# A decoder block with attention, RWKV and experts: paired heads in the recurrence, and rows scattered into a fixed block per expert

## The diff under test

In the mix, heads of a pair use 64-row halves of the array (operands without zero halves), the order of products is changed so that halves alternate, and the norms are computed on 8 values per token, turned by TensorE, instead of on 512. In routing, each normalized row is scattered at once to slot `expert * 128 + rank` of `x_slots` (rows of rank 128 and more go aside); the area is zeroed during the mix. The table stage is gone: expert n always has block n, its rows are loaded directly, and what remains of the table is computed at the start of the experts; the 16 extra blocks stay for overflow and keep the old scatter and gather. The loop over tiles of TensorE in routing is unrolled.

```diff
...
+            xz = d["x_slots"].rearrange("(n p) (c j) -> n p c j", p=P, j=HD)
...
+                for k in range(6):
+                    sp.dma_start(xz[bass.ds((i - 2) * 6 + k, 1)], zeros).then_inc(t["x_zeroed"], 16)
+                for k in range(2):
+                    sp.dma_start(yz[bass.ds((i - 2) * 2 + (SURE + k), 1)], zeros).then_inc(t["x_zeroed"], 16)
...
+                act.activation(kp.rearrange("p c (e k) -> p (c e) k", e=2), kn8.unsqueeze(2).broadcast_to([P, HEADS, HD]), ACT.Sqrt).then_inc(s["rec"], 1)
...
-                v.wait_ge(s["ss"], j + 1)
-                v.tensor_scalar(kp[:, :, :], wide_ps(0), 1e-24, None, ALU.max).then_inc(s["rn"], 1)
+                v.wait_ge(s["ss"], 2 * j + 1)
+                v.tensor_scalar(kn8, bank[0][:, 0:HEADS], 1e-24, None, ALU.max).then_inc(s["rn"], 1)
+                v.wait_ge(s["rn"], 3 * j + 1)
+                v.reciprocal(kn8, kn8).then_inc(s["rn"], 1)
...
-                link(v.reciprocal(kp[:, :, :], kp[:, :, :]))
-                v.tensor_tensor(kk[:, :, :], kk[:, :, :], kp[:, :, :], ALU.mult).then_inc(s["rn"], 1)
...
+                v.tensor_tensor(kk[:, :, :], kk[:, :, :], wide_ps(0), ALU.mult).then_inc(s["rn"], 1)
...
-                v.scalar_tensor_tensor(ar[hp(e), :, e, 0], kk[hp(e)], -1.0, ep[hp(e)], ALU.mult, ALU.mult).then_inc(s["ar"], 1)
-                v.tensor_tensor(ar[hp(e), :, e, 1], cols(CH_RR, j, 4)[hp(e)], cs[hp(e)], ALU.mult).then_inc(s["ar"], 1)
+            def reads(j):
+
+                v.scalar_tensor_tensor(ar[:, :, 0], kk[:, :, :], -1.0, ep[:, :, :], ALU.mult, ALU.mult).then_inc(s["ar"], 1)
+                v.tensor_tensor(ar[:, :, 1], cols(CH_RR, j, 4), cs[:, :, :], ALU.mult).then_inc(s["ar"], 1)
...
+                v.tensor_scalar(vr8, bank[6][:, 0:HEADS], 1.0 / HD, LN_EPS, ALU.mult, ALU.add).then_inc(s["vr"], 1)
...
+                v.reciprocal(vr8, vr8).then_inc(s["vr"], 1)
...
-                link(v.reciprocal(th[:, :, :], th[:, :, :]))
+                v.wait_ge(s["sums"], 4 * m + 4)
                 for p in range(PAIRS):
-                    link.add(v.scalar_tensor_tensor(yT[:, p], yT[:, p], lng[:, p:p + 1], th[:, p], ALU.mult, ALU.mult))
+                    link.add(v.scalar_tensor_tensor(yT[:, p], yT[:, p], lng[:, p:p + 1], wide_ps(0)[:, p], ALU.mult, ALU.mult))
...
-                for n in range(2):
-                    for p in range(PAIRS):
-                        last = pe.matmul(wide_ps(n)[:, p], wup[:, n, p * P:(p + 1) * P], lora[:, :], start=True, stop=True)
-                    last.then_inc(s["mmw"], 1)
+                for p in range(PAIRS):
+                    for n in range(2):
+                        last = pe.matmul(wide_ps(n)[:, p], wup[hp(n), n, p * P:(p + 1) * P], lora[hp(n), :], start=True, stop=True)
+                        if p == PAIRS - 1:
+                            last.then_inc(s["mmw"], 1)
...
-                pe.matmul(bank[0][:, :], headones[:, :], kp[:, :, :].rearrange("p c j -> p (c j)"), start=True, stop=True).then_inc(s["ss"], 1)
+                for p in range(PAIRS):
+                    last = pe.matmul(bank[0][:, 2 * p:2 * p + 2], kp[:, p], headones[:, 0:P:HD], start=True, stop=True)
+                last.then_inc(s["ss"], 1)
+
+            def key_norms(j):
+                pe.wait_ge(s["rec"], j + 1)
+                for p in range(PAIRS):
+                    last = pe.transpose(wide_ps(0)[:, p], kp[:, p], ident[:, :])
+                last.then_inc(s["ss"], 1)
...
-                        pe.matmul(bank[RING[h % 4]][:, 0:BAND], qs[:, h // 2, :], kb[:, h // 4, h % 2, :], start=True, stop=True).then_inc(s["qk"], 1)
+                        pe.matmul(bank[RING[h % 4]][:, 0:BAND], qs[hp(h), h // 2, :], kb[hp(h), h // 4, :], start=True, stop=True).then_inc(s["qk"], 1)
...
-                for h in range(HEADS):
-                    p = h // 2
-                    if h < 4 and not first:
-                        pe.wait_ge(s["lgt"], HEADS * m + 5 + h)
-                    if h >= 4:
-                        pe.wait_ge(s["msk"], HEADS * i + h - 3)
-                    both = ar[:, p, h % 2].rearrange("k a j -> k (a j)")
-                    pe.matmul(bank[RING[h % 4]][:, 0:2 * P], bt[:, p], both, start=True, stop=True)
-                    pe.matmul(bank[RING[h % 4]][:, 2 * P:4 * P], kt[:, p], both, start=True, stop=True).then_inc(s["mmM"], 1)
-                    if h == 3:
+                for p in range(PAIRS):
+                    for h in (2 * p, 2 * p + 1):
+                        if h < 4 and not first:
+                            pe.wait_ge(s["lgt"], HEADS * m + 5 + h)
+                        if h >= 4:
+                            pe.wait_ge(s["msk"], HEADS * i + h - 3)
+                        pe.matmul(bank[RING[h % 4]][:, 0:2 * P], bt[hp(h), p], ar[hp(h), p].rearrange("k a j -> k (a j)"), start=True, stop=True)
+                    for h in (2 * p, 2 * p + 1):
+                        pe.matmul(bank[RING[h % 4]][:, 2 * P:4 * P], kt[hp(h), p], ar[hp(h), p].rearrange("k a j -> k (a j)"),
+                                  start=True, stop=True).then_inc(s["mmM"], 1)
+                    if p == 1:
                         pe.wait_ge(s["tok"], 4 * i + 2)
...
-                for g in range(2):
-                    for h in range(g, HEADS, 2):
-                        last = pe.matmul(wide_ps(5 + g)[:, h // 2], ar[:, h // 2, g, 0], bt[:, h // 2], start=True, stop=True)
-                    last.then_inc(s["mmA"], 1)
+                for h in range(HEADS):
+                    last = pe.matmul(wide_ps(5 + h % 2)[:, h // 2], ar[hp(h), h // 2, 0], bt[hp(h), h // 2], start=True, stop=True)
+                    if h >= HEADS - 2:
+                        last.then_inc(s["mmA"], 1)
...
-                            pe.matmul(o, S0[:, h // 2], ar[:, h // 2, h % 2, 0], start=True, stop=False)
-                            last = pe.matmul(o, rvtok[:, h // 2, hp(h)], mats[:, h, 1, 0], start=False, stop=True)
+                            pe.matmul(wide_ps(0)[hp(h), h // 2], S0[hp(h), h // 2], ar[hp(h), h // 2, 0], start=(h < 2), stop=False)
+                        for h in range(HEADS):
+                            last = pe.matmul(wide_ps(0)[hp(h), h // 2], rvtok[:, h // 2, hp(h)], mats[:, h, 1, 0], start=False, stop=(h >= HEADS - 2))
...
+                    pe.matmul(wide_ps(3)[hp(h), h // 2], S0[hp(h), h // 2], ar[hp(h), h // 2, 1], start=(h < 2), stop=False)
+                for h in () if first else range(HEADS):
                     o = wide_ps(3)[hp(h), h // 2]
-                    pe.matmul(o, S0[:, h // 2], ar[:, h // 2, h % 2, 1], start=True, stop=False)
                     pe.matmul(o, U[:, h], mats[:, h, 0, 1], start=False, stop=False)
-                    last = pe.matmul(o, v_h, mats[:, h, 1, 1], start=False, stop=True)
+                    last = pe.matmul(o, rvtok[:, h // 2, hp(h)], mats[:, h, 1, 1], start=False, stop=(h >= HEADS - 2))
                 if not first:
...
-                pe.matmul(bank[6][:, :], headones[:, :], tmp[:, :, :].rearrange("p c j -> p (c j)"), start=True, stop=True).then_inc(s["sums"], 1)
+                for p in range(PAIRS):
+                    last = pe.matmul(bank[6][:, 2 * p:2 * p + 2], tmp[:, p], headones[:, 0:P:HD], start=True, stop=True)
+                last.then_inc(s["sums"], 1)
...
-                for g in range(KV):
-                    for e in range(2):
-                        o = wide_ps(1)[HD * e:HD * e + HD, 2 * g:2 * g + 2]
-                        hs = slice(4 * g + e, 4 * g + 4, 2)
-                        vc = slice(HD * g, HD * g + HD)
-                        pe.matmul(o, vtok[:, 0, vc], pT[:, 0, hs], start=True, stop=False)
-                        pe.matmul(o, vtok[:, 1, vc], pT[:, 1, hs], start=False, stop=False)
-                        last = pe.matmul(o, vtok[0:META, 2, vc], pTm[:, hs], start=False, stop=True)
+                for part in range(3):
+                    for g in range(KV):
+                        for e in range(2):
+                            o = wide_ps(1)[HD * e:HD * e + HD, 2 * g:2 * g + 2]
+                            hs = slice(4 * g + e, 4 * g + 4, 2)
+                            vc = slice(HD * g, HD * g + HD)
+                            if part < 2:
+                                pe.matmul(o, vtok[:, part, vc], pT[:, part, hs], start=(part == 0 and g == 0), stop=False)
+                            else:
+                                last = pe.matmul(o, vtok[0:META, 2, vc], pTm[:, hs], start=False, stop=(g == KV - 1))
                 last.then_inc(s["O"], 1)
+                pe.wait_ge(s["sd"], m + 1)
+                for p in range(PAIRS):
+                    last = pe.transpose(wide_ps(0)[:, p], th[:, p], ident[:, :])
+                last.then_inc(s["sums"], 1)
...
+                link.add(v.scalar_tensor_tensor(spot[:, 0], r_n, P - 0.5, aside[:, bass.ds(n, 1), :].rearrange("p a k -> p (a k)"), ALU.is_gt, ALU.mult))
```

(110 more changed lines are left out.)

259 lines of the change are left out of this document (108 added, 151 removed).

## What the kernel has to compute

```python
xn = rmsnorm(h, norm_mix_g[l])
cols = xn @ w_in[l]                          # attention, rwkv and gate columns
att_out = sliding_window_attention(q, k, v, attn_sinks[l]) @ w_o_attn[l]   # 8 heads, 2 kv heads, window 128
rwkv_out = rwkv7_time_mix(rwkv_c, ...) @ w_o_rwkv[l]                       # 8 heads of 64
h = h + (gates[:, :, 0] * att_out + gates[:, :, 1] * rwkv_out) @ w_out[l]
h = h + hierarchical_moe(rmsnorm(h, norm_ffn_g[l]), ...)
# rwkv7_time_mix, per token:
kk = kk / max(sqrt(sum(kk * kk)), 1e-12)     # norm over the 64 of a head
S = S * w_t + (S @ a_t) b_t + v_t k_t        # a_t = -kk, b_t = kk * a
y = S @ r_t;  y = (y - mean(y)) * rsqrt(var(y) + LN_X_EPS)
# hierarchical_moe: group of 8 experts by argmax, top 2 in it; per expert
hmid = silu(xblk @ e_gate[e]) * (xblk @ e_up[e]);  out = hmid @ e_down[e]  # 1024 -> 256 -> 1024
```

## Where the time went without the edit

| what | us |
|---|---|
| time, median of 3 runs | 1870.46 |
| the profiled execution: its own time / its span | 1874.99 / 1873.2 |
| input projection | about 45 to 490 |
| mix: its 9 blocks; from one block to the next | about 490 to 1127; 71.2 |
| stretch 780 to 850: TensorE / VectorE / ScalarE busy | 64.99 / 46.20 / 42.20 of 70 |
| one block, score products L965 and L966: 32 instructions | 6.9 |
| one block, L1020 and L1021: 32 instructions of 64 columns of the array | 1.95 |
| one block, L990, 16 instructions of 128 columns | 1.9 |
| one block, attention output L1099 to L1101: 24 instructions | 6.9 |
| one block, from the first L942 to the first L990 (the front) | 14.3 |
| routing, from one tile to the next | 16.8 |
| last rank of routing to first expert product | 1395.2 to 1444.0 |
| experts: from one block to the next, steady | 11.4 |
| gather of one block's rows, issue to landing, median | 9.8 |
| combine | about 1820 to 1873 |

### Profiler output for the unedited kernel

One profiled execution on the slowest core, in us unless ns is written; L12 is line 12 of the kernel. 1 busy time (PEld: TensorE's weight loads), 2 busy tenths in 40 slices (PEclk: granted clock), 3 DMA queues, 4 the chain that ended last, 5 costly groups with the idle time before them and its releaser, 6 DMA issues. The chain is left out here.

```text
span 1873.2 us, 25372 instructions
## 1 busy us (share of the span) xinstructions
PE 1641.3 (88%) x9196; PEld 1270.4 (68%) x9196; DVE 751.7 (40%) x1369; ACT 609.7 (33%) x1279; POOL 119.1 (6%) x162
## 2 busy tenths in 40 slices
PE   3899999999479999999999998979952999999976
PEld 2899999999368778778788786845531444444432
DVE  3333331110666756756756726413340111121115
ACT  6211111111246566466475453003320111111114
POOL 0000000000010110100100100000003110101002
PEclk9899999999689999999999998989965999999998
DMA  3211112221900000000000004432217899999966
GB/s 115 63 45 48 52 51 78 90 90 56 207 31 17 24 0 24 24 0 24 24 0 24 0 1 144 164 114 81 104 41 225 319 381 361 368 381 365 361 229 249
DMA packets 129877, 232.88 MB, mean 124 GB/s; under 512 B 48544, under 2 KB 94240, under 8 KB 116528
## 3 DMA queue, kind: packets, MB, share of 16 engines
q1 hardware_dynamic: 122416, 207.23, 32.1%
q0 software_dynamic: 7424, 25.18, 3.9%
HBM read 186.21 MB, written 46.17 MB: 124 GB/s over the span
## 5 line engine op out<-in xcount | busy, mean ns | idle before, releaser
L341 PE MATMUL proj_ps<-xh,wh 128*128 128x348 f32 x864 | 279.0, 323 | 7.9 <-DVE wl L390 7.9
L341 PE MATMUL proj_ps<-xh,wl 128*128 128x348 f32 x864 | 278.6, 322 | 0.0
L341 PE MATMUL proj_ps<-xl,wh 128*128 128x348 f32 x864 | 278.1, 322 | 0.0
L1673 PE MATMUL hh_ps<-w_gu,xT 128*128 128x512 f32 x512 | 228.2, 599 | 1.5 <-issue 1.2
L1673 PEld LDWEIGHTS hh_ps<-w_gu,xT 128*128 128x128 f32 x512 | 96.1, 193 | 111.1 <-issue 111.1
L341 PEld LDWEIGHTS proj_ps<-xh,wh 128*128 128x128 f32 x864 | 162.8, 188 | 8.3 <-DVE wl L390 8.3
L390 DVE TENSOR_TENSOR wl<-w_in_sb,wh 128x1024 fp32r<-128x1024 f32 x36 | 44.1, 1226 | 297.7 <-ACT wh L352 297.7
L341 PEld LDWEIGHTS proj_ps<-xl,wh 128*128 128x128 f32 x864 | 163.2, 189 | 0.0
L341 PEld LDWEIGHTS proj_ps<-xh,wl 128*128 128x128 f32 x864 | 162.8, 188 | 0.0
L990 PE MATMUL mix_ps<-T_m,mats 128*128 128x128 f32 x816 | 112.1, 283 | 29.4 <-DVE T_m L797 15.4
L990 PEld LDWEIGHTS mix_ps<-T_m,mats 128*128 128x128 f32 x816 | 99.0, 193 | 42.5 <-DVE T_m L814 15.7
(11 more groups left out here) (303 smaller groups left out, 2708.6 us busy)
## 6 DMA issues: line engine op xcount, KB each, us to landing
w_gu<-in_e_gate SPq DMA_DIRECT2D x32, 1024.0 KB, 6.8
w_gu<-in_e_up SPq DMA_DIRECT2D x32, 1024.0 KB, 10.8
w_dn<-in_e_down SPq DMA_DIRECT2D x32, 1024.0 KB, 13.0
w_in_sb<-in_w_in SPq DMA_DIRECT2D x36, 512.0 KB, 4.0
y_rows<-y SPq DMA_DIRECT2D x32, 512.0 KB, 13.6
bias<-in_c_bias SPq DMA_DIRECT2D x8, 1088.0 KB, 5.0
gates<-raw SPq DMA_DIRECT2D x16, 512.0 KB, 4.9
y_rows<-cT SPq DMA_DIRECT2D x16, 512.0 KB, 6.2
```

The source lines that it names most:

```text
L341: last = pe.matmul(ps[:, u, g, 0:GROUP], a[:, u, k], b[:, k, cols], start=(k == 0 and a is wh and b is xh), stop=(k == KD - 1 and b is xl))
L1673: last = pe.matmul(ps_h[:, u % 2].rearrange("p a f -> p (a f)"), xT[:, u % 2, k], w[:, u, :, k], start=(k == 0), stop=(k == KD - 1))
```

## On the chip

The kernel now needs 2.7% less time.

With the change the kernel takes 1819.82 us (median of 4 runs, 1816.42 to 1824.95), beside 1870.68 us (1870.45 to 1871.8, 4 runs) before: ratio 0.9734, with an interval of 0.9719 to 0.975. That is 50.9 us less, where 73 us were forecast. The profiled execution took 1824.95 us, its span 1822.1 us; it is the slowest of the four, 5 us over the median, so distances read from its trace are a little long.

A forecast was written before the change was run, and what follows sets the result against it. The prediction took TensorE to pace nearly all of a recurrence block, VectorE its front after the change. From 1870 us it took 49 us for the recurrence and 24 us for the passage: 1797 us, range 1770 to 1828 us.

The forecast's parts named there:

- the passage between routing and experts: From last rank to first expert product: 49 us before, about 25 us after, saving 24 us.
- the term of the recurrence: Recurrence, paced by TensorE: pairing heads on array halves saves 49 us over seven full blocks.
- The term of 7 us a block: Each full recurrence block: tail 1.3 us, front 2.6 us and middle 3 us saved, taken as 7 us.
- front: Front of a recurrence block: falls from 14.3 to about 11.7 us only, as VectorE's masking and bias become the pace.
- middle: Middle of a recurrence block: given 3 us; state readout was to shrink by up to 2 us, low-rank product by 1 us.
- tail: End of a recurrence block: 1.3 us saved, root, transposes and a multiply behind the attention output replacing the second reciprocal.
- Halves of the array run at once: Recurrence: paired heads' products overlap on separate array halves; the attention output's 6.9 us shrinks by about 3 us.
- The state readout: Recurrence block: its products on array halves were to shrink by up to 2 us.
- The two big reciprocals: VectorE in the recurrence: loses two of about 3.34 us each; the first off the path, the second in the tail.
- the table hides behind the first loads: Start of the experts: the table's remaining work on VectorE was to hide behind the first loads.
- The fixed blocks: Experts: all fit one block each, 32 weight loads, extra branch unused, 11.4 us a block, paced by TensorE.
- The other side: Halves don't overlap, seven blocks lengthen by 2 us each, routing slows by 20 us: 1880 us; slower given 0.03.

## Afterwards

### Why the gain was 50.9 us and not 73

The forecast was 1797 us: 49 us from the recurrence, seven full blocks at 7 us, and 24 us from the passage between routing and experts. The kernel took 1819.82 us. The outcome is inside the range given (to 1828 us), and the direction was right; the term of the recurrence was about twice too large. That the outcome lies inside is in part luck: the short first block gained 10.6 us that no term counted, and without them it would have been about 1830 us.

**The main cause.** With the mix (the recurrence with its attention) put back to its old form, and all else of the change kept, the kernel took 1844.96 us; so the mix brought 25.1 us and the rest 26.1 us (before: 1871.06 us on that chip). The mix brought so little mainly because TensorE's granted clock fell. Over stretches of 71 us in the mix it was 0.98 to 1.00 before, and is 0.93 to 0.95 after. In a full block read line by line it goes to its 1.2 GHz level at three places, each behind a wait for VectorE. At the front of a block there is a new wait of 2.02 us. Ahead of the first inversion product the wait is 2.90 us (before 1.67 us), as the products ahead of it are shorter and VectorE's are not; the sixteen instructions behind it take 3.28 us instead of 1.92. The third place lies behind the sums over keys, now products of 2 columns, and a wait of 1.22 us that was 1.41 us before; it is slow in four of the seven full blocks and not in the other three. That it is the clock was shown by giving TensorE useless products in the three gaps: the kernel got faster, 1803.05 us, at a clock of 1.00 and 68.06 us a block. The products in the two later places alone gave 1804.37 us, those in the front one alone 1818.35 us. So the lower clock cost 16.8 us of the mix's gain. By the times nearly all of that lies behind the two later gaps; in the traces filling the front gap shortens a full block by 0.5 to 1.2 us, which the spread of the times hides. The forecast took every product at its full-clock time; that is the step that failed, and no line of the forecast asked what shorter products do to the gaps between them. The Trainium skill, page "TensorE: Matmul & The Clock Gate", section "HAM oscillation — how this bites in real kernels", tells of a loop in which TensorE is throttled again behind every wait and loses half of the throttled time. The trace agrees that the clock falls again and again behind waits, here for VectorE and not, as there, for DMA. By that reading 10 us at the lower level would be 5 us lost in a block, an estimate by that page; the fillers gave back 3.6 us in the block read line by line (71.66 to 68.06) and 2.8 us on average (70.9 to 68.06).

**The term of 7 us a block, part by part.** In one block of each kernel, in us:

| stretch | before | after | after, gaps filled | change forecast | change with gaps filled |
|---|---|---|---|---|---|
| front: first score of attention to first inversion product | 15.7 | 15.6 | 14.7 | -2.6 | -1.0 |
| middle: to the readout | 38.7 | 41.2 | 38.5 | -3.0 | -0.2 |
| tail: readout to the next block | 17.7 | 14.9 | 14.9 | -1.3 | -2.8 |

The forecast had the front before at 14.3 us and the attention output at 6.9 us. Both were misread: in the trace of the kernel before, the first attention score of this block starts at 698.42 us and the first inversion product at 714.14, which is 15.7 us, and the attention output lasts 6.3 us (764.16 to 770.47).

- Halves of the array run at once: right. Four score instructions on 64 rows go by in 0.43 us where two of 128 rows did; the attention output went from 6.3 to 2.9 us, where about 3 us less had been forecast.
- The state readout was to shrink by up to 2 us and did not: 2.6 us before (752.82 to 755.46), 2.8 after (884.67 to 887.49). Its 48 instructions were already on halves of 64 columns and passed every 0.055 us before, and every 0.06 us after.
- The tail was to lose 1.3 us and lost 2.8: 3.4 by the attention output, less 0.6 us for turning the norms. The forecast had reckoned with VectorE taking the place of TensorE there.
- The front was to lose 2.6 us, by VectorE's masks and bias as the pace. It lost 0.1, and 1.0 with full clock. VectorE does not begin early enough: it waits 2.9 us for the turned norms, then finishes the last block (827.98 to 830.87 us) before it turns to the new one, and TensorE waits 2.02 us for that. Front and tail together were to lose 3.9 us, and lost 3.8 with the gaps filled.
- The middle was to lose 3 us. Even at full clock it lost only 0.2. Its inversion products use all 128 rows, so that there was little to pair but the low-rank product (1.1 us for 1.9), and turning the norms of the keys took 0.6 us of that back. Beyond the 1 us for the low-rank product this part of the term had no row behind it.
- The first, short block was left out of the sum of gains, though the forecast's 71.2 us a block is a mean that takes it in; a full block took 72.3 us. The short block gained 10.6 us (63.3 to 52.7). Before, TensorE waited 10.05 us for VectorE ahead of its first scores and 6.29 us behind its last product, and VectorE was busy 42.8 of its 63.3 us; after, these waits are 3.95 and 0.61 us, with a new one of 4.67 us for the norms of the keys, and VectorE is busy 31.19 of 52.7. More than half of what the traces show of the mix's gain up to its last block (20.4 us) comes from there.
- The two big reciprocals: with the norms computed over 512 values again the kernel took 1827.33 us, 7.5 us more. They were worth removing, although one was thought to be off the path.

**The passage**, forecast 24 us, gained 32.4 us in the trace from last rank to first expert product (49.0 to 16.7 us). The landing of the scatter had been taken as 10 us, from the gather of before; its median is 3.5 us, and with the change of stage 4.8 us passed. Rows and weights took 8.5 us instead of 11. 2.6 us of it are given back in the experts. There the statement that the table hides behind the first loads failed: VectorE waited 11.80 us for the last small constant of the table, until 1392.74 us, and hands over the first hidden values only at about 1401 us, for which TensorE waits 2.92 us. In time, the passage and all behind the mix gave 26.1 us, near the forecast. The fixed blocks held as forecast: 32 weight loads, 11.4 us a block.

**The other side** (halves that don't overlap, zeroing that slows routing by 20 us) did not come. Writing nearly twice the zeroes in the mix gave 1819.89 us, no difference, and the way from the first product of merge to the last rank of routing became 1.1 us shorter.

So 22 us are missing: 24 in the recurrence, less 2 that the passage gave more. Of the 24, 16.8 are the clock, by the runs. The other 7 are a balance, read from the traces: at full clock a full block gained 4.2 us (72.3 to 68.06) and not 7, which is 19 us less over seven blocks, and what the forecast had not counted, the first block and the end of the mix behind the last one, brought about 12.

What exactly makes the clock fall stays open. In the last block of the kernel after, a gap of 3.09 us stood ahead of the same inversion products, and they ran at full speed (2.02 us of busy time for sixteen), while in the block read line by line a gap of 2.90 us was followed by the lower level (3.44 us). A gap makes a fall possible, and not certain.

### What to carry to other kernels

When TensorE's products are made shorter in a loop that it paces, look at the granted clock in the windows of the trace before counting the gain, and at the gaps in front of those products: the work taken away may be what held the clock. A test is cheap: put products nobody reads into the gap; if the kernel gets faster with more work, it was the clock, and the gap should get real work from elsewhere in the block. And count each phase by what paces it: pairing halves of the array gave 3.4 us where TensorE had worked through 24 instructions in series, and nothing where two already ran at once or where the products use all rows.

### What the runs showed of the hardware

- More work made it faster: five useless products of 512 columns in a block took 16.8 us off 1819.82 us.
- A wait of 2.90 us was followed by the lower level, in a loop in which TensorE was busy 62.75 of 71 us; a wait of 3.09 us ahead of the same products in another block was not. Products of 2 columns with a wait of 1.22 us behind them were followed by slow products in four blocks of one trace and by fast ones in three.
- The busy time of a slow product is no sign of a lower clock by itself: 64-row score instructions show 436 to 502 ns in the change, and still 376 to 402 ns at a clock of 1.00, beside 379 ns for those of 128 rows before, though two of them run at once. The distance of starts (0.43 us for four, or 1.0 us) tells them apart.
- An indirect scatter of 128 rows of 4 KB landed in 3.5 us (median of 16). Raising the traffic in the background of the mix from 73 to 117 GB/s cost nothing that can be measured.
